# FFN input transposed by DMA in place of TensorE, in a hybrid attention and retention layer

### Which function is being tuned?

```python
def layer(x, mod, ...):
    sh_a, sc_a, g_a, sh_f, sc_f, g_f = jnp.split(mod, 6, axis=-1)
    h = rms_norm(x, norm_a) * (1.0 + sc_a) + sh_a
    mix, ... = token_mixer(h, ...)                # attention and retention, gated, then @ w_out
    x = x + g_a * mix
    h = rms_norm(x, norm_f) * (1.0 + sc_f) + sh_f # <- the rows that are transposed
    x = x + g_f * ((silu(h @ w_g) * (h @ w_u)) @ w_d)
    return x, ...
```

### Which lines change?

Per token tile, one DMA with a transpose, issued from SyncE, writes `xnn` into `hT`. TensorE's 16 transposes and the two copies are taken out. `h2front` waits for the previous tile's DMA, `h2mod` for the DMAs of its four tiles. In the list of steps, `h2trans` of a tile stands right behind its `h2front`, and `h2mod` two tile steps earlier than before.

```diff
     def tail(p):
         t = 2 * p
         P.add("rstd2", p)
-        P.add("h2front", t, P.h2_reader.get(0))
+        P.add("h2front", t)
+        P.add("h2trans", t)
         yield
         yield
         yield
-        for t in (2 * p, 2 * p + 1):
-            P.h2tr[t] = (P.bank(6, 0, 1), P.bank(7, 1, 0))
-            P.add("h2trans", t, *P.h2tr[t])
-            P.h2_reader[0] = P.h2tr[t][1]
-            if t == 2 * p:
-                P.add("h2front", t + 1, P.h2_reader[0])
-            yield
-            yield
+        P.add("h2front", t + 1)
+        P.add("h2trans", t + 1)
+        yield
+        yield
         if p % 2 == 1:
             for k in range(16):
                 P.add("h2mod", p // 2, k)
...
 # TensorE
-    def h2trans(t, ua, ub):
-        pe.wait_ge(S.xnn, t + 1)
-        for k8, u in enumerate((ua, ub)):
-            bank_free(u)
-            for kk in range(8):
-                k = k8 * 8 + kk
-                ins = tr(tp(u)[:, kk * 128:(kk + 1) * 128], T.xnn[:, k * 128:(k + 1) * 128], identb[:])
-            ins.then_inc(S.full[u.b], 1)
...
 # ScalarE
-    def h2trans(t, ua, ub):
-        bank_full(ua)
-        t0 = t * 128
-        nc.scalar.copy(out=hT[:, 0:8, t0:t0 + 128], in_=tp(ua).rearrange("p (k t) -> p k t", k=8)).then_inc(S.adone[ua.b], 1)
-
     def h2mod(b, k):
         if k % 2 == 0:
             for t in range(4):
-                ua, ub = P.h2tr[4 * b + t]
-                act.wait_ge(S.adone[ua.b], ua.adone)
-                act.wait_ge(S.vdone[ub.b], ub.vdone)
+                act.wait_ge(S.h2t[t], 16 * (b + 1))
...
 # VectorE (h2trans and h2mod changed in the same way)
-    def h2front(t, reader):
-        if reader is not None:
-            dve.wait_ge(S.full[reader.b], reader.full)
+    def h2front(t):
+        if t > 0:
+            dve.wait_ge(S.h2t[(t - 1) % 4], 16 * ((t - 1) // 4 + 1))
         dve.wait_ge(S.tb, P.tbx[t, 3])
         TS(T.xnn[:], T.x1[:, t % 4, :], T.nw4[:, 4 + t % 2:5 + t % 2], None, ALU.mult).then_inc(S.xnn, 1)
...
 # SyncE
+    def h2trans(t):
+        sp.wait_ge(S.xnn, t + 1)
+        nc.sync.dma_start_transpose(out=T.hT[:, :, t * 128:(t + 1) * 128], in_=T.xnn[:]).then_inc(S.h2t[t % 4], 16)
```

More of the change, by code:

```diff
@@ L799, in make_plan @@
     nsq = [0]
-    P.h2tr = {}
-    P.h2_reader = {}
     P.op_last = {}
@@ L1327, in pe_program @@
                 rvmm=rvmm, rk=rk, rq=rq, rg=rg, kz=kz, umm=umm, rscore=rscore, head=head, rout=rout, mod_rows_out=mod_rows_out,
-                gate=gate, ba=ba, br=br, oproj=oproj, h2trans=h2trans, ffg=ffg, ffu=ffu, down=down, dlast=dlast)
+                gate=gate, ba=ba, br=br, oproj=oproj, ffg=ffg, ffu=ffu, down=down, dlast=dlast)
     for kind, *a in P.items:
@@ L1589, in act_program @@
                 vpart=vpart, vtile=vtile, exp=exp, decay=decay, rvout=rvout, ret0=ret0, rk=rk, rq=rq, kz=kz, rg=rg, state0=state0, lstep=lstep,
-                pstep0=pstep0, gate=gate, oproj=oproj, h2trans=h2trans, h2mod=h2mod, ffg=ffg, devict=devict, dpart=dpart, ylast=ylast)
+                pstep0=pstep0, gate=gate, oproj=oproj, h2mod=h2mod, ffg=ffg, devict=devict, dpart=dpart, ylast=ylast)
     for kind, *a in P.items:
@@ L1988, in h2mod @@
             for t in range(4):
-                ua, ub = P.h2tr[4 * b + t]
-                dve.wait_ge(S.adone[ua.b], ua.adone)
-                dve.wait_ge(S.vdone[ub.b], ub.vdone)
+                dve.wait_ge(S.h2t[t], 16 * (b + 1))
             w = 0 if b < 2 else 1
@@ L2037, in dve_program @@
                 mod_rows=mod_rows, mod_rows_out=mod_rows_out, ba=ba, br=br, oproj=oproj, rstd2=rstd2, h2front=h2front,
-                h2trans=h2trans, h2mod=h2mod, ffu=ffu, devict=devict, y_out=y_out, fnmul=fnmul, dpart=dpart, ylast=ylast)
+                h2mod=h2mod, ffu=ffu, devict=devict, y_out=y_out, fnmul=fnmul, dpart=dpart, ylast=ylast)
     for kind, *a in P.items:
@@ L2265, in sp_program @@
                 or_out=or_out, mod_rows_out=mod_rows_out, load_oa0=load_oa0, load_rest=load_rest, load_last=load_last, mT_out=mT_out,
-                load_mT=load_mT, x_in=x_in, x_spill=x_spill,
+                load_mT=load_mT, x_in=x_in, h2trans=h2trans, x_spill=x_spill,
                 load_bcg=load_bcg, load_bcf=load_bcf, x1_in=x1_in, y_out=y_out, ylast=ylast, end=end)
@@ L2459, in build @@
         S.x1_in, S.x1_out, S.xnn, S.h2_act, S.h2_dve = sems("x1_in", 4), sems("x1_out", 4), sem("h2_normed"), sem("h2_act"), sem("h2_dve")
+        S.h2t = sems("h2_transposed", 4)
         S.yv, S.yv_act, S.fn, S.y_out, S.yl_out = sem("y_made"), sem("y_made_act"), sem("fn_mul"), sems("y_out", 4), sems("yl_out", 4)
```

### Where does the old version spend its time?

One profiled execution on the slowest core, in us unless ns is written; L12 is line 12 of the kernel. 1 busy time (PEld: TensorE's weight loads), 2 busy tenths in 40 slices (PEclk: granted clock), 3 DMA queues, 4 the chain that ended last, 5 costly groups with the idle time before them and its releaser, 6 DMA issues.

```text
span 3484.2 us, 52084 instructions; the slowest of 8 cores (3470.4 to 3484.2 us)
## 1 busy us (share of the span) xinstructions
PE 3324.3 (95%) x19749; PEld 1712.8 (49%) x19749; DVE 1071.8 (31%) x2662; ACT 736.7 (21%) x1590; POOL 183.1 (5%) x346
## 2 busy tenths in 40 slices
PE   1799999989999999999999999999999999999998
PEld 1345566646666644444444444444444444444444
DVE  1276553345555662111111462110121001300103
ACT  3245666522222220000000231100000000000002
POOL 0000000000000000000000000000000000000000
PEclk9899999999999999999999999999999999999999
DMA  9933211157777368422225949998899988999985
GB/s 205 185 71 66 42 41 44 32 99 143 142 136 143 80 134 199 79 58 61 58 58 112 260 154 189 189 169 152 151 188 194 171 155 154 162 218 172 170 145 133
DMA packets 86802, 462.89 MB, mean 133 GB/s; under 512 B 11232, under 2 KB 28576, under 8 KB 35232
## 3 DMA queue, kind: packets, MB, share of 16 engines
q0 software_dynamic: 51168, 348.15, 57.9%
q1 hardware_dynamic: 35392, 111.43, 9.2%
HBM read 759.66 MB, written 48.01 MB: 232 GB/s over the span
## 4 chain that ended last, share of the span: by engine, by line
PE 86%; DMA 7%; DVE 3%; issue 2%; ACT 1%; DVEq 0%; SPq 0%; ACTq 0%; POOLq 0%
PE pbk L1290 25%; PE pbk L1150 16%; PE pbk L1312 12%; PE pbk L1244 9%; PE pbk L1051 6%; PE pbk L1142 5%; PE pbk L1269 4%; PE pbk L1125 3%; DMA sb_xsl<-x 2%; PE pbk L1099 2%; DMA sb_wsl<-w_mod 2%; DMA sb_wsl<-w_g 1%; PE pbk L1042 1%; DMA sb_wsl<-w_out 1%; PE pbk L1322 1%
## 5 line engine op out<-in xcount | busy, mean ns | idle before, releaser
L1290 PE MATMUL pbk<-sb_hT,sb_wsl 128*128 128x512 bf16 x4224 | 912.8, 379 | 2.0 <-DMA sb_wsl<-w_g 1.9
L1150 PE MATMUL pbk<-sb_hT,sb_wsl 128*128 128x512 bf16 x3072 | 687.8, 381 | 4.5 <-ACT sb_kzb L1339 4.5
L1290 PEld LDWEIGHTS pbk<-sb_hT,sb_wsl 128*128 128x128 bf16 x4224 | 413.1, 98 | 500.4 <-issue 2.9
L1150 PEld LDWEIGHTS pbk<-sb_hT,sb_wsl 128*128 128x128 bf16 x3072 | 299.5, 98 | 351.9 <-issue 12.0
L1312 PE MATMUL pbk<-sb_wsl,sb_hid 128*128 128x512 bf16 x1936 | 418.3, 379 | 0.0
L1607 DVE TENSOR_TENSOR sb_hid<-pbk,sb_su 128x512 bf16<-128x512 f32 x132 | 91.1, 692 | 775.7 <-PE pbk L1290 775.7
L1312 PEld LDWEIGHTS pbk<-sb_wsl,sb_hid 128*128 128x128 bf16 x1936 | 189.4, 98 | 228.4
L1051 PE MATMUL pbk<-sb_wsl,sb_hT 128*128 128x512 bf16 x1024 | 257.1, 390 | 5.5 <-ACT sb_hT L1339 2.5
L1339 ACT ACTIVATE sb_pT<-pbk 128x512 bf16<-128x512 f32 x416 | 228.8, 598 | 103.6 <-PE pbk L1099 87.6
L1339 ACT ACTIVATE sb_su<-pbk 128x512 bf16<-128x512 f32 x132 | 78.8, 597 | 787.0 <-PE pbk L1290 787.0
L1607 DVE TENSOR_TENSOR sb_tB<-pbk,sb_bcg 128x512 f32<-128x512 f32 (+1 forms) x97 | 66.1, 682 | 430.7 <-PE pbk L1312 362.2
(11 more groups left out here) (167 smaller groups left out, 2411.4 us busy)
## 6 DMA issues: line engine op xcount, KB each, us to landing
sb_wsl<-w_g POOLq DMA_DIRECT2D x66, 1024.0 KB, 21.9
sb_wsl<-w_u POOLq DMA_DIRECT2D x66, 1024.0 KB, 21.3
sb_wsl<-w_d POOLq DMA_DIRECT2D x60, 1024.0 KB, 8.9
sb_wsl<-w_in POOLq DMA_DIRECT2D x57, 1024.0 KB, 14.9
sb_wsl<-w_mod POOLq DMA_DIRECT2D x48, 1024.0 KB, 10.6
sb_x<-x SPq DMA_DIRECT2D x12, 1024.0 KB, 7.9
x1s<-sb_x SPq DMA_DIRECT2D x12, 1024.0 KB, 4.4
sb_x<-x1s SPq DMA_DIRECT2D x12, 1024.0 KB, 37.3
```

Of the source, the lines that this page charges most:

```text
L1150: ins = mm(pbk[u.b][:], lhsT=wv(ld, 16, 256)[:, k, c0:c0 + 128], rhs=hT[:, k, b * 512:(b + 1) * 512], start=k == 0, stop=k == 15)
L1290: ins = mm(pbk[u.b][:], lhsT=wv(ld, 16, 256)[:, k, e * 128:(e + 1) * 128], rhs=hT[:, k, b * 512:(b + 1) * 512], start=k == 0, stop=k == 15)
```

### What were the times without the change?

| | us |
|---|---|
| time, median of 3 | 3494.64 (3492.63 to 3640.57) |
| the profiled execution's own time | 3485.57 |
| its span, slowest core | 3484.2 (cores 3470.4 to 3484.2) |
| TensorE busy | 3324.3 (95%) |
| VectorE busy | 1071.8 (31%) |
| ScalarE busy | 736.7 (21%) |
| DMA engines' share, software queue (weights) and hardware queue | 57.9% and 9.2% |
| 1996 to 2024 us, within the output projection: TensorE, VectorE, ScalarE busy | 28.00, 15.58, 11.79 |
| the same stretch: granted TensorE clock, DMA share | 1.00, 0.41 |
| 2136 to 2190 us, within the first FFN block: TensorE busy, DMA share | 54.00, 1.01 |

### Faster or slower?

Change in run time: +3.2%.

The changed kernel is slower: the ratio of its time to that of the kernel before is 1.0318 (95% interval 1.0301 to 1.0335). Its profiled execution took 3609.16 us against 3485.57, and the span of the slowest core grew from 3484.2 to 3608.1 us. The forecast was 3484 us, with 3535 as the upper end of the range.

What follows compares the result with a forecast made beforehand. The prediction took TensorE to set the pace where the change acts: 3494.6 - 12.7 = 3481.9 us, plus 2 us for small waits, gave 3484 us, range 3475 to 3535.

Steps and rivals of the forecast that it cites:

- TensorE sets the pace, and 12 x 1.06 = 12.7 us leave its queue.: Output projection and FFN start: gapless TensorE matmuls set the time; removing twelve transpose groups of 1.06 us saves 12.7 us.
- In the output projection a DMA lands soon enough, and the banks' reserve covers the rest.: Output projection: 0.5 MB lands in 3 to 5 us, nobody waits; at 10 to 15 us little is lost.
- the banks' reserve: TensorE's six banks of 3.46 us each, about 20 us of matmuls it can run while VectorE waits.
- In the FFN the weight loads fill the queues (1 MB lands in 25.5 us), but the last DMA has some 27 us.: FFN start: despite weight loads landing in 25.5 us, the last transposing DMA has some 27 us.
- The strongest other side: In five pairs, DMAs of 30 us or more lose 15 to 20 us each, near 3580 us; over 2% slower: 0.15.

### Why was the prediction wrong?

**The main cause.** The transposing DMAs of three of the twelve token tiles, 8, 10 and 11 (counted from 0), met the FFN's weight loads and landed in 68.1, 78.1 and 76.2 us. In front of the FFN's matmuls TensorE of the slowest core then stood idle for 122.7 us, where it stood 2.0 us before: 99.9 us because VectorE and ScalarE, in order, waited for these DMAs, and 22.8 us because the weight loads beside them came late as well (on six of the other cores the late weights were 49 to 76 us). With those three and tile 9 given back to TensorE, and eight tiles still transposed by DMA, the kernel took 1.0014 (0.9984 to 1.0045) of the time before. With the weight loads of that stage cut to a thirty-second of their columns, all twelve DMAs landed within 12.8 us and the idle time was 2.2 us. The sum closes: 122.9 us more idle time of TensorE in all and 1.0 us more busy time are the 123.9 us by which the slowest core's span grew. The busy time did not fall by the removed transposes' 12.7 us because 9.5 us more went into the FFN's matmuls, which ran at a lower granted clock just after the stops (0.50 in the first 3 us after the longest), and 3.0 us into matmuls of an earlier stage.

**TensorE sets the pace, and 12 x 1.06 = 12.7 us leave its queue.** Right. The stage had no gap before, and the transposes are gone after. In the run with the light weight loads, where nothing else was late, the median core of the die that kept its clock ended 12 to 16 us earlier than in the kernel before.

**In the output projection a DMA lands soon enough, and the banks' reserve covers the rest.** Right for tiles 0 to 7. The prediction reckoned 3 to 5 us for 0.5 MB at a plain DMA's rate, and that with 10 to 15 us little would be lost. The smallest landing is 4.3 us, and for tiles 0 to 7, with the queueing behind stores and loads, the longest is 12.9 us. VectorE waited 8.8 us once, and its part of the modulation 7.9 and 6.7 us; TensorE never stopped for it. The size of the reserve was wrong: the prediction took six banks, about 20 us. VectorE's wait for tile 8 was 64.1 us in the changed kernel, 29.0 with the weights in packets a quarter as long, 22.5 with a plain copy in 256-byte pieces and 18.5 with one in rows of 4 KB; TensorE stopped for 55.5, 20.4, 16.7 and 9.7 us, so the reserve there was 6 to 9 us. The Trainium skill, Advanced Engine Details and Errata, section X-Bar Transpose (TRN2), says that transposing DMAs are as fast as regular ones. With nothing else on the engines the runs agree: 4.3 us for the transposing DMA and 4.1 us for a plain copy of the same 0.5 MB in pieces of 256 bytes. Beside the weight loads they do not: 68 to 78 us against 27 to 56 us.

**"In the FFN the weight loads fill the queues (1 MB lands in 25.5 us), but the last DMA has some 27 us."** This step failed. It gave the transposing DMA no time of its own beside the weight loads, and set the weight load's 25.5 us against the 27 us at hand, as if a DMA of half the bytes could not take longer. It took 76.2 us, and TensorE stopped 38 us after it was issued. The weight load has rows of 8 KB; the transposing DMA has some 2080 packets of 256 bytes, 130 for each of the 16 DMA engines, and each of them can come behind a packet of the other queue. A plain copy in the same 256-byte pieces at the same place landed in 26.5, 47.0 and 55.8 us (3520.4 us in all), the same bytes in rows of 4 KB in 22.5, 13.9 and 11.6 us (3485.4 us). With the weights brought in packets a quarter as long, the transposing DMAs landed in 31 to 33 us and the kernel took 3500.9 us. The kernel before took 3485 to 3491 us beside these. The Trainium skill, DMA: Bandwidth & Descriptors, section Queues, rings and completion order, states that each DMA engine takes turns between the queues that have work for it, and changes over only at the end of a packet. The copies in pieces and in rows agree with it in their order. In strict turns with one weight packet of 0.65 us each, the 128 pieces of an engine would take 83 us (an estimate from these figures); the plain copy took 26.5 to 55.8 us, and during its last landing 1221 small packets passed beside 670 of the weights.

**The step also looked at the last tile only.** Tile 8's tail (its normalising, transposing and modulation) runs in the last pair of the output projection, where the first FFN weights are already being loaded (from about 2076 us on). Its DMA stood some 11 us behind two stores of 1 MB and met the weights, and VectorE waited for it 64.1 us in order to write tile 9 into the one buffer `xnn`. On the slowest core that first wait cost the most, 55.5 us of TensorE.

**The strongest other side: the DMA runs at a small part of a plain one's rate, 30 us or more per tile in every pair, near 3580 us.** VectorE's wait beyond the banks' reserve was one part of what happened. That its time came near is chance, as it added up five pairs with 15 to 20 us each, and there were three late tiles with far longer waits. It asked whether the transposing DMA is slow by itself, and gave being slower by over 2% a chance of 0.15; it is not slow by itself, as nine tiles of twelve landed in 4.3 to 12.9 us. The question to ask was what else would be on the DMA engines at that moment.

**What stays open.** In the middle of tile 11's landing (2275 to 2290 us) a packet of the transposing DMA took 0.80 us of an engine, against 0.02 us with nothing beside it, and against 0.02 us for a packet of the plain copy beside the same weight loads. So it was the transposing DMA's own packets that took up the engines, and only beside them did the weight loads come late: 60 weight packets passed in those 15 us, and 670 in 30 us beside the plain copy. Why the transposing DMA's packets take so long there is not settled. There was only one weight packet for every seven of them, so turns within one engine don't explain it. A possible reason is that the 16 engines go in step: 128 steps in which all wait for the one that is in a weight packet of 0.6 us would give 77 us. That is an estimate from these traces, and the run with weight packets a quarter as long (31 us, and not 19) supports it only in part. Nor were the engines busy throughout: in the last 7 us of tile 8's landing both queues together took 9% of them, for 75 small packets and 16 of the weights.

### What carries over to other kernels?

Before work is moved from a compute engine to a DMA, look at what the DMA engines do at each of the places where it will run, and compare packets as well as bytes: here many small packets beside a stream of large ones came late, and a transposing DMA came latest and held up the stream too. If an in-order engine waits for such a DMA, the wait to compare with the reserve is the landing at the busiest place, and not the median (9.2 us here, with three of 68, 78 and 76). Where a gain is 0.4% of the time, a single wait of this kind eats it several times over.

### What did the runs show of the hardware?

- A transposing DMA of 0.5 MB from SBUF to SBUF landed in 4.3 us on quiet engines and in 68 to 78 us beside weight loads of 1 MB, in rows of 8 KB, on the other queue. It goes as about 2080 packets.
- It slowed its neighbours too: the DMA engines counted as fully busy at 36 GB/s in all, its small packets took 0.80 us each instead of 0.02, and the weight loads took 43 to 53 us instead of 25.5. A plain copy in the same 256-byte pieces did not do that: the weight loads beside it landed in 13 to 14 us.
- Loads in rows of 2 KB instead of 8 KB more than halved that landing, to 31 to 33 us, with no visible loss of the loads' own rate: 4.22 MB in the 30 us from 2124 to 2154 us, against 4.25 MB in the same stretch of the kernel before.
- The granted clock was 0.50 while TensorE stood idle from 2106 to 2156 us, still 0.50 from 2156.8 to 2160 us with its matmuls running again, and 1.00 from 2163 to 2218 us. With four stops the FFN's group of matmuls took 9.5 us longer.
- The Trainium skill, DMA: Bandwidth & Descriptors, section Rules for kernel authors, says that a transpose next to ordinary DMAs needs nothing. No order between them was needed for the data here; for the time it matters what those ordinary DMAs are, 4.3 us or 78 us.
